# An expert with 129 to 192 tokens on gathered rows, and norms with a reciprocal root from ScalarE

### Which function is being tuned?

```python
def rms_norm(x, g):
    x32 = x.astype(F32)
    y = x32 * lax.rsqrt(jnp.mean(x32 * x32, axis=-1, keepdims=True) + NORM_EPS)
    return (y * g.astype(F32)).astype(x.dtype)

def moe_swiglu(h, w_router, b_router, w_gate, w_up, w_down):   # 8 experts, width 3584
    t = h.reshape(nb * ns, d)                                   # 256 x 1024
    logits = (t @ w_router + b_router).astype(F32)
    top_vals, top_idx = lax.top_k(logits, 2)
    top_w = jax.nn.softmax(top_vals, axis=-1)
    gates = jnp.sum(jax.nn.one_hot(top_idx, N_EXPERTS) * top_w[..., None], axis=1)
    out = jnp.zeros((nb * ns, d), F32)
    for e in range(N_EXPERTS):
        out = out + gates[:, e:e + 1] * swiglu(t, w_gate[e], w_up[e], w_down[e])
```

### Which lines change?

An expert with 129 to 192 tokens becomes one item of gathered rows: the first 128 rows as in a narrow item, and the remaining 64 as a tail, whose high and low parts stand side by side as the 128 columns of one stationary tile (`xb`, `hb`). The tail's gate and up results come out with the two parts on different partitions, and a product with `fold` (two identity matrices of 64, one below the other) adds them and transposes at once. The halves of this item go in another order (all gate and up blocks, then all down blocks), over 7 ring slots; the other 7 hold its intermediates. A further expert over 128 tokens, or one over 192, is run as two narrow items. The bookkeeping after the router is rewritten for this. The norms call the reciprocal root on ScalarE in place of a root there and a reciprocal on VectorE.

```diff
+def wide_halves():
+    out = [(kind, j, h) for j in range(FT) for kind in "GU" for h in range(2)]
+    return out + [("D", j, h) for j in range(FT) for h in range(2)]
+WIDE_SLOTS = 7
+WIDE_T_AFTER = {4 * j + 5: j for j in range(FT)}
...
-                act.activation(nrm[:, 1, :], nrm[:, 0, :], ACT.Sqrt).then_inc(std_ready, 1)
+                act.activation(nrm[:, 2, :], nrm[:, 0, :], ACT.Abs_reciprocal_sqrt).then_inc(std_ready, 1)
...
-                link(v.reciprocal(nrm[:, 2, :], nrm[:, 1, :]))
...
+            link(v.tensor_scalar(fits, psum[6][:, 256:256 + NE], float(P + TAIL), None, ALU.is_le))
...
+            def wide_item(i):                                        # VectorE
+                v.wait_ge(tail_xh, 1)
+                v.tensor_tensor(xb[:, :, TAIL:2 * TAIL], ...)        # low part of the tail's rows
...
+                for n in range(NH):
+                    v.wait_ge(hi_ready, i * NH + (n + 1))
+                    v.wait_ge(lo_used, i * NH + (n + 1))
+                    v.tensor_tensor(wlo[:, n % LO_SLOTS, :], ring[:, s * HW:(s + 1) * HW], ...).then_inc(lo_ready, 1)
+                    if n >= 3 and WIDE_HALVES[n - 3][0] == "U" and WIDE_HALVES[n - 3][2]:
+                        v.tensor_copy(uB[:, :], psum[WIDE_BANKS["UB"][j % 2]][:, :]).then_inc(tail_u, 1)
+                        v.tensor_tensor(hid_e[:, :], silu_g[:, :], ...).then_inc(he_ready, 1)
+                    if n - 3 in WIDE_T_AFTER:
+                        v.tensor_tensor(hB..., sB..., ...).then_inc(tail_h, 1)
+                        v.tensor_tensor(hlW[:, 4 * j:4 * j + 4, :]..., ALU.subtract).then_inc(hl_ready, 1)
+                    if n - 4 in WIDE_T_AFTER:
+                        v.tensor_tensor(hb[:, 4 * j:4 * j + 4, TAIL:2 * TAIL], ...).then_inc(tail_hl, 1)
+                for q in range(4):
+                    v.tensor_tensor(yW[:, q, :], psum[WIDE_OUT[q]][:, :], g2_row..., ALU.mult).then_inc(wide_y, 1)
+                for q in range(4):
+                    v.wait_ge(wide_yh, q + 1)
+                    v.tensor_tensor(yWl[:, q, :], yW[:, q, :], yWh..., ALU.subtract).then_inc(wide_yl, 1)
+                for m in range(4):
+                    v.wait_ge(wide_comb, m + 1)
+                    v.scalar_tensor_tensor(o, psum[SPARE_BANKS[m]][:, :], now[...], o, ALU.mult, ALU.add)
...
+            def wide_product(i, n):                                  # TensorE
+                pe.wait_ge(hi_ready, i * NH + (n + 1))
+                if kind == "D":
+                    if h == 0:
+                        pe.wait_ge(hl_ready, i * FT + max(j + 1, FT - 1))
+                        pe.wait_ge(tail_hl, max(j + 1, FT - 1))
...
+                for a_, b_, xh, xl, xt, at_ in parts:
+                    for d, o in enumerate(at_):
+                        mm(a_[:, :], xh[d], hi[:, o:o + 512], start=opens and d == 0, stop=False)
+                        mm(a_[:, :], xl[d], hi[:, o:o + 512], start=False, stop=False)
...
+                        ins = mm(b_[:, :], xt[d], hi[:, o:o + 512], start=opens and d == 0, stop=False)
+                ins.then_inc(hi_used, 1)
+                for a_, b_, xh, xl, xt, at_ in parts:
+                    for d, o in enumerate(at_):
+                        mm(a_[:, :], xh[d], lo[:, o:o + 512], ...)
+                        ins = mm(b_[:, :], xt[d], lo[:, o:o + 512], ...)
+                ins.then_inc(lo_used, 1)
+            def wide_item(i):
+                for kc in range(KC):
+                    for tb in range(TB):
+                        ins = mm(psum[7][:, kc * TAIL:(kc + 1) * TAIL], y_tok[...], selB[:, tb, 0:TAIL], ...)
+                ins.then_inc(tail_gath, 1)
+                for n in range(NH):
+                    wide_product(i, n)
+                    if n in WIDE_T_AFTER:
+                        pe.wait_ge(tail_g, j + 1)
+                        pe.wait_ge(tail_u, j + 1)
+                        for src_, o in ((gB, gb), (uB, ub)):
+                            for c in range(4):
+                                mm(o[:, c * TAIL:(c + 1) * TAIL], src_[:, c * P:(c + 1) * P], fold[:, :], start=True, stop=True)
+                        pe.wait_ge(he_ready, i * FT + (j + 1))
+                        for c in range(4):
+                            ins = nc.tensor.transpose(ga[:, c * P:(c + 1) * P], hid_e[:, c * P:(c + 1) * P], ident[:, :])
+                        ins.then_inc(t_done, 1)
...
+                for m in range(4):
+                    pe.wait_ge(wide_yl, 2 * h + 2)
+                    for b_, st in enumerate((selT, selTB)):
+                        mm(psum[SPARE_BANKS[m]][:, :], st[...], yWh[:, q, :], ...)
+                        ins = mm(psum[SPARE_BANKS[m]][:, :], st[...], yWl[:, q, :], ...)
+                    ins.then_inc(wide_comb, 1)
...
-                pe.wait_ge(xwl_ready, 4)
-                with pe.Fori(0, wide) as k:
-                    for n in range(NH):
-                        wide_product(i, k, n)
```

More of the change, by code:

```diff
@@ L158 @@
 GATHER_AFTER = {AT[("D", FT - 3, 1)]: 0, AT[("D", FT - 2, 1)]: 1}
-MAX_WIDE = 3
-MAX_ITEMS = NE + 1
-MAX_ROWS = NE + MAX_WIDE + 1
+MIN_NARROW, MAX_NARROW = NE - 1, NE + 2
+MAX_ROWS = NE + 4
+TAIL = 64
+def wide_halves():
+    out = [(kind, j, h) for j in range(FT) for kind in "GU" for h in range(2)]
+    return out + [("D", j, h) for j in range(FT) for h in range(2)]
+WIDE_HALVES = wide_halves()
+WIDE_SLOTS = 7
+assert NH % WIDE_SLOTS == 0
+WIDE_T_AFTER = {4 * j + 5: j for j in range(FT)}
+WIDE_BANKS = {"GA": (0, 1), "UA": (2, 3), "GB": (6, 5), "UB": (7, 4)}
+SPARE_BANKS = (0, 2, 6, 7)
+WIDE_EXTRA = (1, 3, 5, 4)
+WIDE_OUT = (1, 5, 3, 4)
 MAGIC = 1.5 * 2.0 ** 23
@@ L299, in trunk @@
         picked = at("picked", [P, MAX_ROWS, 4, NE], M + 5888)
[L301 to L307, removed]
+        W = 56 * KB
+        hhW = at("hhW", [P, 4 * FT, P], W, F32R)
+        hlW = at("hlW", [P, 4 * FT, P], W + 14 * KB, F32R)
+        hb = at("hb", [P, 4 * FT, P], W + 28 * KB, F32R)
+        xb = at("xb", [P, KC, P], W + 42 * KB, F32R)
+        gB = at("gB", [P, 512], W + 46 * KB)
+        uB = at("uB", [P, 512], W + 48 * KB)
+        selB = at("selB", [P, TB, P], W + 50 * KB)
+        selTB = at("selTB", [P, T], W + 51 * KB, F32R)
+        fold = at("fold", [P, TAIL], W + 52 * KB)
+        sB = at("sB", [P, 4, TAIL], W + 53 * KB)
+        hB = at("hB", [P, 4, TAIL], W + 54 * KB)
+        yW = at("yW", [P, 4, 512], W)
+        yWl = at("yWl", [P, 4, 512], W, F32R)
+        yWh = at("yWh", [P, 4, 512], W + 8 * KB, F32R)
+        yx_hi2 = at("yx_hi2", [P, 512], M + 11072, F32R)
         ldt_rows = at("ldt_rows", [P, 4], R + 416)
@@ L386, in trunk @@
         items_ready, g2row_ready = sem("items_ready"), sem("g2row_ready")
[L387 to L390, removed]
+        tail_sel, tail_gath, tail_xh, tail_xl = (sem(n) for n in ("tail_sel", "tail_gath", "tail_xh", "tail_xl"))
+        tail_g, tail_u, tail_s, tail_h, tail_hh, tail_hl = (
+            sem(n) for n in ("tail_g", "tail_u", "tail_s", "tail_h", "tail_hh", "tail_hl"))
+        wide_y, wide_yh, wide_yl, wide_comb = (sem(n) for n in ("wide_y", "wide_yh", "wide_yl", "wide_comb"))
         raw_in = [sem(f"raw_in{n}") for n in range(RAW_SLOTS)]
@@ L491, in _, with half @@
                     sp.dma_start(early(n, 4)[:, 0:2, :], src.rearrange("(k p) n -> p k n", p=P)).then_inc(a, 16)
-            def half(e, n):
-                kind, j, h = HALVES[n]
-                s = n % RAW_SLOTS
+            def half(e, n, halves=HALVES, slots=RAW_SLOTS):
+                kind, j, h = halves[n]
+                s = n % slots
                 e1 = bass.ds(e, 1)
@@ L519, in _ @@
             sp.wait_ge(items_ready, 1)
-            total = sp.value_load(counts_i[0:1, 2:3], min_val=NE, max_val=MAX_ITEMS)
-            with sp.Fori(1, total) as i:
+            narrow = sp.value_load(counts_i[0:1, 0:1], min_val=MIN_NARROW, max_val=MAX_NARROW)
+            wide = sp.value_load(counts_i[0:1, 1:2], min_val=0, max_val=1)
+            last = sp.value_load(counts_i[0:1, 2:3], min_val=MIN_NARROW - 1, max_val=MAX_NARROW - 1)
+            with sp.Fori(1, narrow) as i:
                 e = sp.value_load(order_i[0:1, bass.ds(i, 1)], min_val=0, max_val=NE - 1)
@@ L525, in _ @@
                     half(e, n)
-            sp.wait_ge(lo_ready, total * NH)
+            with sp.If(wide > 0):
+                e = sp.value_load(order_i[0:1, bass.ds(narrow, 1)], min_val=0, max_val=NE - 1)
+                for n in range(NH):
+                    sp.wait_ge(lo_ready, last * NH + (NH + n + 1 - (RAW_SLOTS if n < WIDE_SLOTS else WIDE_SLOTS)))
+                    half(e, n, WIDE_HALVES, WIDE_SLOTS)
+            sp.wait_ge(lo_ready, (narrow + wide) * NH)
             sp.dma_start(fin_g[:, :], final_g.rearrange("(a n) -> a n", a=1).broadcast_to([P, D])).then_inc(fg_in, 16)
@@ L932, in _ @@
             act.wait_ge(items_ready, 1)
-            narrow = act.value_load(counts_i[0:1, 0:1], min_val=NE - MAX_WIDE, max_val=NE)
```

(180 more changed lines are left out.)

134 lines of the change are left out of this document (43 added, 91 removed).

### Where does the old version spend its time?

How to read it: one execution, slowest core, us unless ns; L and a number is a source line. 1 busy time by engine, 2 the same in 40 slices (tenths; PEclk the granted TensorE clock), 3 DMA queues, 4 the chain that set the end, 5 groups by cost and what they waited for, 6 DMA issues and landing times.

```text
span 1706.8 us, 26361 instructions
## 1 busy us (share of the span) xinstructions
PE 1625.1 (95%) x10059; PEld 1411.0 (83%) x10059; DVE 1275.1 (75%) x1363; ACT 1008.5 (59%) x1001; POOL 216.9 (13%) x251
## 2 busy tenths in 40 slices
PE   6988899997988899999999999999999998999996
PEld 4767799996677788888888888888888887999996
DVE  4896566557955898888988998988988987454443
ACT  4555554543135677776876877777777775343333
POOL 0770155622920000000000000000000000000000
PEclk9998999997999899999999999999999998999998
DMA  9954376754847699999999999999999996555300
GB/s 298 338 206 150 112 263 220 237 183 153 283 159 274 237 356 367 342 358 373 342 369 354 351 358 348 362 362 348 368 360 343 369 364 221 199 186 184 124 1 37
DMA packets 231201, 463.26 MB, mean 271 GB/s; under 512 B 18255, under 2 KB 57687, under 8 KB 231127
## 3 DMA queue, kind: packets, MB, share of 16 engines
q1 hardware_dynamic: 229591, 461.55, 76.4%
q10 hardware_dynamic: 1536, 0.68, 0.2%
HBM read 461.15 MB, written 1.05 MB: 271 GB/s over the span
## 4 chain that ended last, share of the span: by engine, by line
PE 84%; DVE 6%; ACT 3%; POOL 3%; DMA 1%; issue 1%; SPq 1%; ACTq 0%; DVEq 0%; POOLq 0%
PE bank L1912 16%; PE bank L1915 16%; PE bank L1918 16%; PE bank L2006 14%; PE bank L1572 11%; PE bank L1727 3%; DVE bank L1182 2%; PE bank L1656 1%; PE bank L1878 1%; PE bank L1958 1%; DMA ring<-in_mod_w_dram 1%; PE bank L1771 1%; ACT yT L726 1%; POOL tapsum L598 1%; DVE ring_lo L1100 1%
## 5 line engine op out<-in xcount | busy, mean ns | idle before, releaser
L1445 DVE TENSOR_TENSOR wlo<-ring,whi 128x2048 fp32r<-128x2048 f32 x294 | 667.6, 2287 | 96.1 <-PE bank L1918 77.8
L949 ACT ACTIVATE whi<-ring 128x2048 fp32r<-128x2048 f32 x294 | 561.4, 1918 | 164.7 <-PE bank L1915 164.6
L1912 PE MATMUL bank<-whi,xe_hi 128*128 128x512 f32 x784 | 307.2, 392 | 5.2 <-ACT whi L949 5.2
L1915 PE MATMUL bank<-whi,xe_lo 128*128 128x512 f32 x784 | 306.3, 391 | 0.0
L1918 PE MATMUL bank<-wlo,xe_hi 128*128 128x512 f32 x784 | 210.4, 390 | 0.0
L1500 DVE TENSOR_TENSOR wlo<-ring,whi 128x2048 fp32r<-128x2048 f32 x42 | 96.2, 2292 | 114.2 <-ACT whi L988 86.7
L1912 PEld LDWEIGHTS bank<-whi,xe_hi 128*128 128x128 f32 x784 | 148.0, 189 | 36.2 <-issue 5.4
L1915 PEld LDWEIGHTS bank<-whi,xe_lo 128*128 128x128 f32 x784 | 147.9, 189 | 30.7
L1918 PEld LDWEIGHTS bank<-wlo,xe_hi 128*128 128x128 f32 x784 | 147.7, 188 | 30.9
L1912 PE MATMUL bank<-whi,hh 128*128 128x512 f32 x392 | 157.2, 401 | 0.0
L1915 PE MATMUL bank<-whi,hl 128*128 128x512 f32 x392 | 153.1, 391 | 0.0
(11 more groups left out here) (365 smaller groups left out, 2531.6 us busy)
## 6 DMA issues: line engine op xcount, KB each, us to landing
ring<-in_moe_w_gate_dram SPq DMA_DIRECT2D x112, 1024.0 KB, 7.0
ring<-in_moe_w_up_dram SPq DMA_DIRECT2D x112, 1024.0 KB, 7.2
ring<-in_moe_w_down_dram SPq DMA_DIRECT2D x112, 1024.0 KB, 6.6
ring<-in_mod_w_dram SPq DMA_DIRECT2D x24, 2048.0 KB, 9.8
ring<-in_ffn_w_gate_dram SPq DMA_DIRECT2D x11, 1024.0 KB, 6.5
ring<-in_ffn_w_up_dram SPq DMA_DIRECT2D x11, 1024.0 KB, 9.0
ring<-in_ffn_w_down_dram SPq DMA_DIRECT2D x11, 1024.0 KB, 5.1
ring<-in_conv_w_pw_dram SPq DMA_DIRECT2D x8, 1024.0 KB, 12.1
```

The costliest lines, as they stand in the source:

```text
L949: act.activation(whi[:, n % HI_SLOTS, :], ring[:, s * HW:(s + 1) * HW], ACT.Copy).then_inc(hi_ready, 1)
L1445: v.tensor_tensor(wlo[:, n % LO_SLOTS, :], ring[:, s * HW:(s + 1) * HW], whi[:, n % HI_SLOTS, :].bitcast(F32), ALU.subtract).then_inc(lo_r ...
L1912: mm(o[:, :], xh, hi[:, w:w + 512], start=first, stop=False)
L1915: ins = mm(o[:, :], xl, hi[:, w:w + 512], start=False, stop=False)
```

### How fast was the old version?

| | before |
|---|---|
| time, median of 3 | 1709.12 us |
| the profiled execution's own time | 1708.86 us |
| its span | 1706.8 us |
| TensorE busy (matmul) | 1625.1 us, 95% |
| VectorE busy | 1275.1 us, 75% |
| ScalarE busy | 1008.5 us, 59% |
| share of TensorE in the chain that ended last | 84% |
| line 2006 (wide matmuls) in that chain | 14% |
| 1472 to 1690 us (wide item): TensorE, VectorE, ScalarE busy | 218.00, 101.83, 79.29 us of 218 |
| there: granted clock, DMA share, moved | 1.00, 0.35, 117 GB/s |
| 574 to 1460 us (mostly narrow items): granted clock, DMA share, moved | 0.99, 0.97, 350 GB/s |

### What did the forecast say?

TensorE alone was taken to set the pace where the change acts. Products minus 34, entry minus 1.5, end plus 3.5, routing plus 1.4 and norms minus 7 summed to minus 37.6, about 1671 us, range 1660 to 1688.

### Did it help?

Faster: a run takes 1.8% less time than it did.

The kernel went from 1709.28 us to 1678.05 us (medians of four runs each; 1676.72 to 1682.52 after). The ratio is 0.9823 with a 95% interval of 0.9809 to 0.9837: 28 to 33 us fewer.

A forecast was written before the change was run, and what follows sets the result against it.

The forecast's parts named there:

- The pace of the stage: Wide expert's products: TensorE alone sets the pace; 42 halves of 20 steps at 0.228 us take 192 us.
- The size of the products' gain: Wide expert's products: 209 us against 243 with steps, folds, transposes, wait and slow steps, so minus 34 us.
- The folds: Wide expert: seven times eight folds and four transposes, at most 1.8 us each time, 12 us in all.
- The one stall: Before the down products: wait for the sixth block's tail split, about 3 us once, then some 2 us of slower steps.
- The entry: Before the wide item's products: gathering the tail replaces transposing all tokens, minus 1.5 us.
- The end: Last matmul to the square: four evacuations, splits and products in series take about 9 us for 5.5, plus 3.5.
- Minus 7 for the norms: Norms: five reciprocals of 1.75 us go, four of them probably exposed, minus 7 us.
- plus 1.4 for the routing: Routing: seven more short vector steps add 1.4 us.
- The way to a slower kernel: Wide expert: every block's fold waits for its copies; fourteen stalls of some 5.5 us cost 77 us, near 1745 us.
- The rival of an expert with more than 192 tokens: Wide expert runs as two narrow items of some 123 us each, ending near 1695 us, still faster; chance 0.1.

### Why was the prediction right, and where its terms were off?

The main cause is the wide expert's work on TensorE: 840 steps of 0.2266 us (190 us) in place of 2,016 steps of 0.12 us (242 us). With its folds (the products that add the tail's two parts and transpose them) and its one stall, the products took 214.3 us instead of 243.3, so 29 of the 32 us came from there. With the wide expert's change alone the kernel took 1683.43 us against 1709.87.

**The pace of the stage.** The prediction held that TensorE alone sets the pace there, so that fewer steps shorten the time directly, at 0.228 us a step. That was right. Adding four steps to each half, so that the tail (the 64 rows beyond the first 128) needs 24 as on two tiles, raised the time to 1715.78 us in one run, above the kernel before. The tail's high and low parts side by side on one stationary tile therefore decide between a gain and a small loss. Fewer rows alone give about half of it: the old form on 192 of 256 columns took 1693.38 us in one run, 16 us less, with 227 us for its products, and that without the price of gathering. A step with its own stationary tile fell only from 0.120 to 0.112 us. The new form brings 840 stationary tiles instead of 2,016, and each serves 512 columns.

**The size of the products' gain.** Minus 34 was forecast and minus 29 came; the products were to take 209 us and took 214.3. The steps took 190.4 us for a forecast of 192.

The folds were mis-sized: at the price of a transpose, twelve folds and transposes a block were to cost at most 1.8 us, 12 us in all. A block's took 2.09 us, and with the slightly longer steps behind them equal places lie 6.75 us apart instead of 4.53, so 2.22 us a block and 15.5 in all. A float32 product with `fold` shows as two TensorE instructions and the transposes that gave the price as one each, so a block has 20 instructions and not twelve, at 0.105 us each where the price was 0.148. The Trainium skill (FP8 and Floating Point Precision, section TensorE Precision Notes) counts four passes for true float32; the rows here show two instructions a product, which cannot settle how many passes lie in one.

The one stall, where the first down product waits for the split of the sixth block's tail, was forecast at 3 us and some 2 us of slow steps; the rows show 3.05 us (one step after the last product, at 1581.57, to the next start at 1584.62) and 2.9 us. With that wait alone moved the kernel took 1671.88 us, 6.2 us less. The wait of 2.88 us recurs in other runs, the slow steps vary: behind the same wait 14 steps were slow here, eight with 24 steps a half, and none with the wide expert's change alone, where the granted clock stayed at 1.00. So the forecast of slow steps met its number partly by luck, and what decides whether the clock falls there is not shown.

Left out of the forecast were slow steps at the stage's start (eight steps took 3.36 us, 1440.71 to 1444.07, for 1.81, and four before them 1.09 for 0.91: 1.7 us), four transposes of the selection matrices (0.5) and the way from the last step to the evacuation (0.2). With these the sum closes: 190.4 + 15.5 + 3.0 + 2.9 + 1.7 + 0.5 + 0.2 = 214.2 us.

**The entry and the end.** The entry gained 1.1 us for a forecast of 1.5, but not for the reason given, that gathering the tail replaces transposing all tokens: gathering took 3.97 us at a granted clock of 0.93, and transposing 3.62 us at 0.51. The 1.5 us came from the last narrow item's second half, whose rounding no longer waits for products with the first (5.38 us from its evacuation to the gathering, for 6.85). With the wide expert's change alone the gathering ran at a granted clock of 0.50, took 6.73 us, and the entry was 1.1 us longer than before. So the number was luck. The end was forecast to take about 9 us for 5.5, plus 3.5; it took 10.2, plus 4.65, since TensorE waited 3.87 us there and eight of its 16 products then took 0.40 to 0.43 us a step, near twice the usual.

**Routing and norms.** Minus 7 for the norms and plus 1.4 for the routing, minus 5.6 together, stands against 5.5 us at the experts' first matmul. With the norms' change alone the kernel gained 7.6 us (5.5 to 10), 6.0 of them by the experts' first matmul. From the fifth norm to there the new routing made the way 1.0 us longer with the old norms (30.81 us for 29.84) and 1.5 us with the new (28.62 for 27.16), so plus 1.4 fits. The forecast that four reciprocals of 1.75 us are exposed had the sum nearly right, but the traces show otherwise how it is made up: the first two gave no lead by the next norm, and the whole of it appeared behind the last three, 0.7, 2.6 and 2.7 us. The last two are more than a reciprocal, and what came with them stays open.

**The way to a slower kernel.** It needed every block's fold to wait for its copies (77 us on top of 1671 is 1748 us, not the 1745 given). None did: TensorE's waits from 1428 to 1670 us are four, and only one of them, 2.9 us, lies within the products after their start. The rival of an expert with more than 192 tokens did not apply, since one gathered item ran.

The terms that fell short (products 5 us, end 1) make up most of the distance from the forecast of 1671 us to the measured 1678.05.

### What carries over to other kernels?

Before fewer rows are gathered for a product, count what a step costs besides its columns: where each stationary tile serves few columns, taking columns away saves little (a quarter of the columns, 7% of the step). Swapping the operands, so that the small side is stationary and 512 columns stream, paid here only together with high and low parts on one stationary tile: with 24 steps a half the products took 251.2 us, with 20 they took 214.3, and the old form took 243.3. Parts that share a tile save a whole product for a cheap sum later. Price each added TensorE call from a row of the same type and kind, and look at the first wait at a change of phase: its own length (2.88 us here) was paid in every run that had it, and from nothing to as much again in slow steps.

### What did the runs show of the hardware?

- A step with its own 128 x 128 stationary tile took 0.1117 us with 192 columns and 0.104 to 0.119 us with 64 at a granted clock of 1.00, and 0.2133 us with 64 columns at 0.50. The lowest time of a step follows TensorE's clock.
- The run with 64 columns stayed at the 1.2 GHz level from about 1 us into the item to its end, although its busy row shows 410.00 of 410 us; with 192 columns the row is as full and the clock was 1.00. A full busy row was thus no sign of the full clock.
- Taking work away made a kernel 187 us slower: with a quarter of that expert's columns it took 1895.53 us against 1708.94 us.
- The same wait of 2.88 us of TensorE was followed by 14 slow steps in one run, eight in another and none in a third.
